# Two transformer blocks on one core: the second block's gate arithmetic placed beside its projection, its long convolution's norm as two chains

## What was changed

The gates are worked out inside the projection. TensorE transposes them after the first qk unit, into the bank of the last o unit. VectorE's part is taken in steps, one at the first value unit and one at each of the four o units, where it does one step of the 31 taps in place of two; ScalarE's part is taken at the four value units. Two tiles move: the offsets (MC) into the part of the constants that only the first block reads, the gates (GI, GM) into rows of QK that are written later. One copy of VectorE per direction falls away. The convolution's norm is two chains with rooms and banks of their own; the context's chain starts seven steps later. The mLSTM waits for the norm's reciprocal root and for the copy of the Fourier result, whose banks and tile it takes over.

```diff
@@ TensorE: project
-            stage_units(("qk", l), HH, HL)
+            unit(ids["qk", l][0], HH, HL)
+            gates(l)
+            stage_units(("qk", l), HH, HL, begun=1)
@@ TensorE: conv31_finish (one part per chain)
-            for t0, nt, _ in conv31_parts(ctx):
-                if t0 == 0:
-                    pe.wait_ge(DVE.sem, DVE.at("lo", ("conv31", l), TC, 1))
+            mean, var, room = conv31_room(t0)
+            if t0 == 0:
+                pe.wait_ge(ACT.sem, ACT.at("vf", l, TT // P - 1))
...
@@ TensorE: mlstm
-            pe.wait_ge(DVE.sem, DVE.at("gs", l))
-            pe.wait_ge(ACT.sem, ACT.at("fs", l))
+            for t0, nt in parts2(ctx):
+                pe.wait_ge(ACT.sem, ACT.at("c31_rs", l, t0))
+                pe.wait_ge(ACT.sem, ACT.at("four", l, t0, 1))
@@ block2, on TensorE, ScalarE and VectorE
-            rounds(fourier(l, ctx), conv31_finish(l, ctx))
-            gates(l)
+            rounds(fourier(l, ctx), *(later(0 if t0 else 7, conv31_finish(l, t0, nt)) for t0, nt in parts2(ctx)))
             mlstm(l, ctx)
@@ ScalarE: project
-            values = [value(l, i) for i in range(4)]
+            values, made = [value(l, i) for i in range(4)], gates(l)
             for i in range(4):
                 next(values[i])
                 if i:
                     next(values[i - 1])
+                next(made)
...
             for n, u in enumerate(ids["qk", l]):
                 w_hi(u + AHEAD)
+                if n == 1:
+                    gates_by_token(l)
@@ VectorE: project
+            made = gates(l)
             for name in ("four", "gate", "value", "o"):
-                for u in ids[name, l]:
+                for i, u in enumerate(ids[name, l]):
                     begin(u)
-                    some_taps()
+                    if (name, i) == ("value", 0):
+                        next(made)
+                    if name == "o":
+                        next(made)
+                    some_taps(1 if name == "o" else 2)
...
                 v.wait_ge(ACT.sem, ACT.at("evict", u))
+                if n == 4:
+                    v.wait_ge(PE.sem, PE.at("fs", l))
@@ VectorE: gates, per direction
-            scan(m, f, ALU.add)
-            v.tensor_copy(f, m)
-            v.tensor_tensor(g, g, f, ALU.subtract)
-            scan(m, g, ALU.max)
-            v.tensor_tensor(f, f, m, ALU.add)
+                scan(m, f, ALU.add, d)
+                v.tensor_tensor(g, g, m, ALU.subtract)
+                yield
+                scan(f, g, ALU.max, d)
+                v.tensor_tensor(m, m, f, ALU.add)
+                yield
```

More of the change, by code:

```diff
@@ L58 @@
 CONST = {}
-NCONST = _layout(CONST, [("ident", 128), ("blk", 128), ("attmask", 512), ("levels", 6 * 64), ("level0T", 128), ("lower", 128),
-                         ("upper", 128), ("upper_eq", 128), ("lower_eq", 128), ("c64", 128), ("s64", 128),
-                         ("sel", 512)])
+NCONST = _layout(CONST, [("ident", 128), ("upper_eq", 128), ("lower_eq", 128), ("c64", 128), ("s64", 128), ("sel", 512),
+                         ("blk", 128), ("attmask", 512), ("levels", 6 * 64), ("level0T", 128), ("lower", 128),
+                         ("upper", 128)])
 RW_LEVELS = 7
@@ L134, in fixed @@
         return nc.alloc_sbuf_tensor_at(name, list(shape), dt, offset=off)
-    const = fixed("const", [P, NCONST])
+    const_at = top[0]
+    const = fixed("const", [P, CONST["blk"][0] + 2 * TT])
     ones = fixed("ones", [P, P])
@@ L217, in build @@
     VT = nc.alloc_sbuf_tensor_at("VT", [P, 2, TT], F32, offset=tmpf_at)
[L218 to L222, removed]
+    GI = region("GI", G0 + 4 * TT, [4, 2, TT])
+    GM = region("GM", G0 + 6 * TT, [4, 2, TT])
+    MC = nc.alloc_sbuf_tensor_at("MC", [4, 2, TT], F32, offset=const_at + 4 * CONST["blk"][0])
+    GS = region("GS", B0 + 7040, [P, TT // P, 2, MH])
+    FS = region("FS", B0 + 7088, [P, TT // P, 2, MH])
+    sums = region("sums", B0 + 7136, [P, 32])
+    CT = region("CT", B0 + 2048, [P, 2, TC])
     WT = region("WT", B0 + 1664, [P, 2, 2, T])
@@ L396, in conv31_parts, with conv31_room @@
         return [(TC, T, TC + 30), (0, TC, 0)][:2 if ctx else 1]
+    def conv31_room(t0):
+        return (2, 3, tmpf[:, 2:4, :]) if t0 else (0, 1, CT)
     def hs(x, h, c):
@@ L808, in fourier, with conv31_finish @@
                     yield
-        def conv31_finish(l, ctx):
-            for t0, nt, _ in conv31_parts(ctx):
-                pe.wait_ge(DVE.sem, DVE.at("taps", l))
-                if t0 == 0:
-                    pe.wait_ge(DVE.sem, DVE.at("lo", ("conv31", l), TC, 1))
[L815 to L828, removed]
+        def conv31_finish(l, t0, nt):
+            mean, var, room = conv31_room(t0)
+            pe.wait_ge(DVE.sem, DVE.at("taps", l))
+            if t0 == 0:
+                pe.wait_ge(ACT.sem, ACT.at("vf", l, TT // P - 1))
+            for j in range(2):
+                m = pe.matmul(bank[mean][:, 0:nt], ones[:], CA[:, j, t0:t0 + nt], start=j == 0, stop=j == 1)
+            m.then_inc(PE.sem, PE.tick("c31_mean", l, t0))
+            yield
+            yield
+            for j in range(2):
+                pe.wait_ge(ACT.sem, ACT.at("c31_sq", l, t0, j))
+                m = pe.matmul(bank[var][:, 0:nt], ones[:], room[:, j, 0:nt], start=j == 0, stop=j == 1)
+            m.then_inc(PE.sem, PE.tick("c31_var", l, t0))
+            yield
@@ L830, in gates @@
         def gates(l):
-            for x, name in enumerate(("gates", "limits")):
+            pe.wait_ge(ACT.sem, ACT.at("o_out", l))
+            for x, (name, tile) in enumerate((("gates", GI), ("limits", GM))):
                 for b in range(TT // P):
                     for d in range(2):
-                        at = (2 * b + d) * MH
+                        at = ((x * TT // P + b) * 2 + d) * MH
                         if b == 0:
                             pe.wait_ge(DVE.sem, DVE.at(name, l, d))
-                        m = pe.transpose(bank[6 + x][:, at:at + MH], GI[:, 2 * x + d, b * P:(b + 1) * P],
+                        m = pe.transpose(bank[ids["o", l][-1] % SLOTS][:, at:at + MH], tile[:, d, b * P:(b + 1) * P],
@@ L838, in gates @@
                                          ident[0:4, 0:4])
-                m.then_inc(PE.sem, PE.tick(("gs", "fs")[x], l))
+            m.then_inc(PE.sem, PE.tick("fs", l))
         def offsets(l, i, parts):
@@ L1219, in mix, with to_tile @@
             residual(us, ("ffn", l, 1), True, SLOTS - AHEAD)
-        def to_tile(u, dst, func=ACTF.Copy):
+        def to_tile(u, dst, func=ACTF.Copy, done=None):
             w_hi(u + AHEAD)
@@ L1227, in to_tile @@
             for g, (bo, t0, nt) in enumerate(segs):
-                name = ("evict", u) if g == len(segs) - 1 else ()
+                name = (done or ("evict", u)) if g == len(segs) - 1 else ()
                 act.activation(dst[:, t0:t0 + nt], bank[u % SLOTS + bo][:, 0:nt], func).then_inc(
@@ L1284, in project @@
                     next(values[i - 1])
+                next(made)
             for q, u in enumerate(ids["o", l]):
-                to_tile(u, SO[:, q, :], ACTF.Sigmoid)
+                to_tile(u, SO[:, q, :], ACTF.Sigmoid, ("o_out", l) if q == 3 else None)
                 if q == 0:
@@ L1325, in fourier @@
                     yield
-        def conv31_finish(l, ctx):
-            for t0, nt, _ in conv31_parts(ctx):
-                yield
[L1330 to L1358, removed]
+        def conv31_finish(l, t0, nt):
+            _, var, room = conv31_room(t0)
+            yield
+            if t0 == 0:
+                act.wait_ge(PE.sem, PE.at("vf", l, TT // P - 1))
+            for j in range(2):
+                act.wait_ge(DVE.sem, DVE.at("c31_c", l, t0, j))
+                act.activation(room[:, j, 0:nt], CA[:, j, t0:t0 + nt], ACTF.Square).then_inc(
+                    ACT.sem, ACT.tick("c31_sq", l, t0, j))
+            yield
+            yield
+            act.wait_ge(PE.sem, PE.at("c31_var", l, t0))
+            rstd(room[:, 0, 0:nt], bank[var][:, 0:nt], 256, eps_col, "c31_rs", l, t0)
+            yield
+            for i in range(2):
+                y = CA[:, i, t0:t0 + nt]
+                act.wait_ge(DVE.sem, DVE.at("c31_y", l, t0, i))
+                act.activation(y, y, ACTF.Silu).then_inc(ACT.sem, ACT.tick("c31_silu", l, t0, i))
+                yield
+            for i in range(2):
+                act.wait_ge(ACT.sem, ACT.at("c31_silu", l, t0, i))
+                act.copy(HH[:, 6 + i, t0:t0 + nt], CA[:, i, t0:t0 + nt]).then_inc(
+                    ACT.sem, ACT.tick("hi", ("conv31", l), t0, i))
@@ L1363, in gates, with gates_by_token @@
             for j in range(4):
-                act.dma_start(GI[:, j // 2 + 2 * (j % 2), :], GR[4 * j:4 * j + 4, :]).then_inc(
+                act.dma_start((GI, MC)[j % 2][:, j // 2, :], GR[4 * j:4 * j + 4, :]).then_inc(
                     gates_in.sem, gates_in.tick(*(("gates", l) if j == 3 else ()), by=16))
+            yield
```

(112 more changed lines are left out.)

## The computation

```python
def mlstm_heads(z, w_qk_conv, b_gate):
    qk = dwconv(z[..., Q_OFF:V_OFF], w_qk_conv)                      # 3 taps
    ...
    gates = (z[..., G_OFF:G_OFF + N_GATES].reshape(b_, t_, 4, MLSTM_HEADS) + b_gate)
    fwd = (gates[0], jax.nn.log_sigmoid(gates[1]))
    bwd = (gates[2], jax.nn.log_sigmoid(gates[3]))
# mlstm_chunked works with cumulative sums of the log-sigmoids and running maxima,
# forward and backward, the context's tokens first
def fourier_mix(u):
    y = jnp.real(jnp.fft.fftn(uh, axes=(1, 3), norm='ortho'))
def conv_module(z, w_dw, b_dw, g_ln, b_ln):
    u = a * jax.nn.sigmoid(gt)
    u = dwconv(u, w_dw) + b_dw                                       # 31 taps
    return jax.nn.silu(layernorm(u, g_ln, b_ln))
```

## Baseline

| | before |
|---|---|
| median of three runs, us | 4232.32 |
| the profiled execution's own time, us | 4212.57 |
| span of the profile, us | 4211.3 |
| TensorE busy | 3767.0 us, 89% |
| TensorE weight load busy | 3087.7 us, 73% |
| VectorE busy | 2337.1 us, 55% |
| ScalarE busy | 1453.7 us, 35% |
| chain that ended last | PE 83%, DVE 8%, ACT 6%, DMA 2%, issue 1% |

### One profiled run, no edit

How to read it: one execution, slowest core, us unless ns; L and a number is a source line. 1 busy time by engine, 2 the same in 40 slices (tenths; PEclk the granted TensorE clock), 3 DMA queues, 4 the chain that set the end, 5 groups by cost and what they waited for, 6 DMA issues and landing times.

```text
span 4211.3 us, 45751 instructions
## 1 busy us (share of the span) xinstructions
PE 3767.0 (89%) x18548; PEld 3087.7 (73%) x18548; DVE 2337.1 (55%) x3907; ACT 1453.7 (35%) x2261; POOL 85.9 (2%) x124
## 2 busy tenths in 40 slices
PE   5999988899999999888999996679999969667998
PEld 3888677688878877776887783467888858455886
DVE  5566564488665655636785574445323366445344
ACT  3322452422242235423223424534212252444222
POOL 0000000000000000000000000000000000000000
PEclk8999999899999999989999997889999989888999
DMA  6665210266646633004553120011222212002332
GB/s 223 196 196 157 80 36 1 81 202 192 190 143 195 195 110 100 6 1 150 178 187 105 51 60 31 1 40 51 66 61 66 64 44 78 36 21 65 95 97 84
DMA packets 570833, 414.16 MB, mean 98 GB/s; under 512 B 10848, under 2 KB 535392, under 8 KB 569856
## 3 DMA queue, kind: packets, MB, share of 16 engines
q1 hardware_dynamic: 531680, 269.52, 21.9%
q0 software_dynamic: 32640, 125.84, 8.9%
q10 hardware_dynamic: 6304, 15.89, 1.0%
HBM read 407.95 MB, written 2.10 MB: 97 GB/s over the span
## 4 chain that ended last, share of the span: by engine, by line
PE 83%; DVE 8%; ACT 6%; DMA 2%; issue 1%; ACTq 0%; DVEq 0%
PE bank L450 24%; PE bank L451 24%; PE bank L452 24%; PE bank L889 2%; PE bank L620 1%; PE bank L862 1%; PE bank L804 1%; ACT L959 1%; PE bank L611 1%; ACT L961 1%; DVE OUT L1974 1%; DVE XC L1976 1%; DVE ada_dump L1548 1%; PE bank L536 1%; DVE WL L1530 0%
## 5 line engine op out<-in xcount | busy, mean ns | idle before, releaser
L450 PE MATMUL bank<-H1H,WH 128*128 128x512 f32 x1856 | 742.5, 400 | 80.5 <-DVE H1L L1599 43.7
L1530 DVE TENSOR_TENSOR WL<-stage,WH 128x1024 fp32r<-128x1024 f32 (+1 forms) x518 | 623.4, 1204 | 258.0 <-ACT WH L952 256.9
L451 PE MATMUL bank<-H1L,WH 128*128 128x512 f32 x1856 | 730.5, 394 | 0.0
L452 PE MATMUL bank<-H1H,WL 128*128 128x512 f32 x1856 | 729.9, 393 | 0.0
L952 ACT CAST WH<-stage 128x1024 fp32r<-128x1024 f32 (+1 forms) x518 | 534.8, 1033 | 554.0 <-DMA stage<-in_w_mlp 250.6
L450 PE MATMUL bank<-HH,WH 128*128 128x512 f32 (+1 forms) x1584 | 565.4, 357 | 43.3 <-DVE HL L1599 27.5
L451 PE MATMUL bank<-HL,WH 128*128 128x512 f32 (+1 forms) x1584 | 561.1, 354 | 0.0
L452 PE MATMUL bank<-HH,WL 128*128 128x512 f32 (+1 forms) x1584 | 559.8, 353 | 0.0
L451 PE MATMUL bank<-GL,WH 128*128 128x512 f32 (+1 forms) x1472 | 545.9, 371 | 0.0
L450 PE MATMUL bank<-GH,WH 128*128 128x512 f32 (+1 forms) x1472 | 545.7, 371 | 0.0
L452 PE MATMUL bank<-GH,WL 128*128 128x512 f32 (+1 forms) x1472 | 545.5, 371 | 0.0
(11 more groups left out here) (371 smaller groups left out, 3797.9 us busy)
## 6 DMA issues: line engine op xcount, KB each, us to landing
ada_w<-in_w_ada POOLq DMA_DIRECT2D x120, 1024.0 KB, 5.5
stage<-in_w_ffn_in SPq DMA_DIRECT2D x176, 512.0 KB, 3.9
stage<-in_w_mlp SPq DMA_DIRECT2D x128, 512.0 KB, 3.7
stage<-in_w_ffn_out SPq DMA_DIRECT2D x64, 512.0 KB, 3.9
stage<-in_w_in SPq DMA_DIRECT2D x46, 512.0 KB, 3.6
stage<-in_w_mix_in SPq DMA_DIRECT2D x40, 512.0 KB, 3.7
stage<-in_w_ffn_out SPq DMA_DIRECT2D x32, 384.0 KB, 3.2
stage<-in_w_mix_out SPq DMA_DIRECT2D x16, 512.0 KB, 5.4
```

Of the source, the lines that this page charges most:

```text
L450: pe.matmul(out, WH[:, s, k, :], hi[:, k, t0:t0 + nt], start=first and k == ks[0], stop=False)
L451: pe.matmul(out, WH[:, s, k, :], lo[:, k, t0:t0 + nt], start=False, stop=False)
L452: m = pe.matmul(out, WL[:, s, k, :], hi[:, k, t0:t0 + nt], start=False, stop=last and k == ks[-1])
L1530: v.tensor_tensor(WL[:, s, 0:kt], stage[:, s, 0:kt], WH[:, s, 0:kt].bitcast(F32), ALU.subtract).then_inc(DVE.sem, DVE.tick("w_lo", u))
```

## Timing with the edit

The edit saved 1.4% of the run time.

The changed kernel takes 4166.55 us (median of four runs, 4165.34 to 4168.07) against 4233.38 us (four runs, 4229.09 to 4234.96): the ratio is 0.9862, with a 95% interval of 0.9844 to 0.9879, 66.8 us less.

What follows compares the result with a forecast made beforehand. The prediction took the serial chain of the gates to set the end of both stretches between projection and mLSTM. Its terms, 30 + 30 + 6 - 3 - 1 = 62 us less, gave 4170 us, range 4156 to 4188.

Steps and rivals of the forecast that it cites:

- The start of the mLSTM: Between projection and mLSTM: without the gates' chain, the mLSTM starts 28 to 31 us earlier in layer 0, 28 to 32 in layer 1.
- its chain still follows the Fourier copies on ScalarE: Layer 0, ahead of the mLSTM: the context's reciprocal-root chain stays behind the Fourier copies, so no earlier end was expected.
- The clock: mLSTM's start: TensorE granted over half its clock, first four products about 1.9 us, not 3.75; 3 us per layer with scores.
- The price in the projection: Projection's qk units: transposes cost about 1.5 us per layer; VectorE's four steps of taps, some 9 us, end it 1 to 2 us late.
- the strongest way to the other side: Projection: VectorE falls behind, low parts come late, TensorE stands 4 us in each of 16 qk units; 4236 us; slower: 0.02.
- The sum: Whole kernel: 30 + 30 + 6 - 3 - 1 = 62 us less, 4170 us; faster by over 0.2%: 0.95.

## Afterwards

### Why the prediction was right in its number and wrong in a term

**The main cause.** The gates were a serial chain of 28 us behind the Fourier products and ahead of the mLSTM, in each of two layers, and TensorE had nothing to do beside it but the gates' own small transposes (3.0 of 28.1 us). The trace of before shows the gates' stretch of layer 0, then the whole way from the projection's last product to the first product with V in layers 0 and 1; the trace of after shows the same two ways (stretch, its length; busy us and instructions of TensorE, its weight load, VectorE, ScalarE, GpSimd; granted clock, DMA share, GB/s):

```profile
2571.90:2600.00 28.10, 3.03 (x24) 2.81 (x25) 14.71 (x16) 8.97 (x10) 0.00 (x0) 0.50 0.01 2
2525.80:2607.30 81.50, 42.76 (x150) 24.50 (x149) 29.11 (x44) 35.80 (x54) 0.00 (x0) 0.72 0.10 39
3592.70:3657.60 64.90, 32.56 (x109) 17.02 (x108) 25.21 (x34) 26.59 (x37) 0.00 (x0) 0.71 0.13 50
```

```profile
2530.70:2581.40 50.70, 39.14 (x126) 21.29 (x124) 15.89 (x31) 27.04 (x44) 0.00 (x0) 0.86 0.16 62
3574.70:3608.20 33.50, 26.19 (x85) 13.00 (x83) 9.89 (x17) 17.71 (x27) 0.00 (x0) 0.99 0.24 95
```

With the gates taken out, the way from the projection's last product to the first product with V fell from 81.5 to 50.7 us in layer 0 and from 64.9 to 33.5 us in layer 1: 30.8 + 31.4 = 62.2 us. With the gates moved and the norm left as one chain the kernel took 4165.0 us, the whole gain; with the norm as two chains and the gates left it took 4230.8 us, where the kernel before had 4221.9 us beside it (ratio 1.0014, interval 0.9995 to 1.0033). With a pause of about 30 us in the gates' place, put into the changed kernel, it took 4232.0 us, 65.4 us more than without the pause.

**The start of the mLSTM, right.** The prediction moved it up by 28 to 31 us in layer 0 and by 28 to 32 us in layer 1. The measured 30.8 and 31.4 us, to the first product with V, agree, and the step "its chain still follows the Fourier copies on ScalarE" held: in layer 0 the context's reciprocal root is what the mLSTM now waits for.

**The clock, wrong in sign.** The prediction said that TensorE, without the long gap, "should also be granted more than half its clock" and counted 3 us per layer. In layer 0 the first products still ran at 0.50 and took 3.75 us, although TensorE had been idle for only 4 of the 5 us ahead of them. In layer 1 they ran near the full clock, but nothing came of it. Windows of layer 1 (figures as above) before and then after: the first eight products, the 8.4 us behind them, and the whole mLSTM from its first to its last product with V:

```profile
3650.40:3657.60 7.20, 7.20 (x8) 2.54 (x9) 1.27 (x2) 3.62 (x6) 0.00 (x0) 0.50 0.00 1
3657.60:3666.00 8.40, 8.40 (x52) 6.35 (x51) 5.51 (x14) 3.37 (x6) 0.00 (x0) 1.00 0.00 0
3657.60:3749.70 92.10, 68.09 (x356) 49.21 (x355) 46.99 (x142) 48.50 (x101) 0.00 (x0) 0.89 0.00 1
```

```profile
3599.60:3608.20 8.60, 3.87 (x8) 1.34 (x8) 3.82 (x6) 6.57 (x11) 0.00 (x0) 0.98 0.00 0
3608.20:3616.60 8.40, 8.36 (x46) 6.87 (x47) 5.10 (x11) 3.73 (x7) 0.00 (x0) 0.82 0.00 0
3608.20:3704.20 96.00, 71.86 (x355) 52.11 (x356) 47.52 (x142) 49.62 (x103) 0.00 (x0) 0.84 0.00 1
```

After the change eight products are done in half the time (3.87 us busy, not 7.20), and then TensorE waits 4 us for the first weights, which ScalarE and VectorE make; the products behind them get 0.82 where they had 1.00. The run with the gates moved alone shows that the faster products bought nothing. There they took longer, and the wait for the weights was as much shorter; first that run, then the whole change:

```profile
3598.06 2.37 PE L860 MATMUL bank<-MC,const 4*128 4x512 f32 x4 [0.77 <-ACT tmpf L1337]
3600.36 3.78 PE L875 MATMUL bank<-QK 128*128 128x512 f32 x4
3605.93 2.09 PE L902 MATMUL bank<-VN,WT 128*128 128x129 f32 x8 [1.80 <-DVE WT L2186]
```

```profile
3600.36 1.95 PE L857 MATMUL bank<-MC,const 4*128 4x512 f32 x4 [0.77 <-ACT tmpf L1334]
3602.24 1.99 PE L872 MATMUL bank<-QK 128*128 128x512 f32 x4
3608.24 2.09 PE L899 MATMUL bank<-VN,WT 128*128 128x129 f32 x8 [4.02 <-DVE WT L2186]
```

The first product with V starts 7.87 us behind the first of the eight in the one and 7.88 us behind it in the other. From the first to the last product with V the mLSTM took 126.1 us for 124.6 in layer 0 and 96.0 us for 92.1 in layer 1: 5.4 us longer in all, not 6 us shorter. In layer 1 the idle time inside it is the same (24.1 us for 24.0), and TensorE is busy 3.8 us longer with the same products, at 0.84 where it had 0.89.

**The price in the projection, nearly right.** The transposes cost 1.8 us per layer (1.5 expected), and VectorE ended 0.8 us late in layer 0 (1 to 2 expected), full at 8.0 to 8.2 of 8.3 to 8.4 us per unit. TensorE never stood for VectorE's low parts of the weights, so the strongest way to the other side, TensorE standing for late low parts until the gain is lost, did not come. (That way's sum was off as well: 4 us in each of 16 units are 64 us, which with 4170 us make 4234 us, not 4236.)

**The sum.** The projection's stretch in layer 0 grew by 2.8 us, both ways to the mLSTM shrank by 62.2 us, the two mLSTMs grew by 5.4 us, the stretch from the first mLSTM to the second projection's end by 6.4 us (1.8 us of it transposes) and the end by 1.0 us: 62.2 - 2.8 - 5.4 - 6.4 - 1.0 = 46.6 us, the 1890.0 - 1843.4 us of block 2 in the first trace of either kernel. The prediction had 62 us, all of it in block 2: 15.4 us too much, of which 11.4 us are the clock's term (6 us gained on paper, mLSTMs 5.4 us longer in the trace). The medians fell by 61 to 67 us in two comparisons, so that the number came out right partly by luck: about 46 us are the change's in block 2, and the rest, 15 to 20 us, comes from longer executions of the kernel before, which the prediction did not speak of.

The 46 us are a little low for the gates themselves. Of the 6.4 us between the mLSTMs, the 4.6 us that are not transposes are missing in the run with the gates moved alone (862.6 us for that stretch, against 867.2 with the whole change and 860.8 before), which gained 51.7 us in block 2; and one of five traces of the kernel before has them too (866.0 us). Part of them is the clock. A stretch behind the first mLSTM, before and then after (figures as above):

```profile
2870.00:2900.00 30.00, 27.98 (x174) 24.68 (x174) 18.53 (x36) 20.90 (x41) 0.00 (x0) 1.00 0.25 70
2846.60:2876.60 30.00, 28.49 (x157) 25.19 (x158) 18.47 (x35) 20.54 (x39) 0.00 (x0) 0.89 0.25 70
```

The run with the gates alone is granted 1.00 there and that one trace of before 0.89. Whether the norm's second chain brings the loss on or chance does, no run separates.

**What stays open.** Traced executions of the kernel before between 4210 and 4228 us differ mainly in block 1's two mixers, 386 to 404 us together, where no instruction was changed; only some of block 1's constants lie at other places of the same tile. Twelve timed runs, eight of the changed kernel and four with the gates moved alone, lay between 4162.5 and 4168.7 us, too close together for a block 1 that is long in some of them, while the variant with a pause, whose constants lie as in the changed kernel, spread over 22 us again. So the place of the constants is not enough to hold the spread down. That the change, which acts later in the program, keeps executions from being long is measured; why, no run shows. Filling most of the gap of the kernel before with products whose result nothing reads did not do it (4225.8 us, 4210.8 to 4232.7), but 8 us of the gap stayed idle there, so that the idle gap itself is not ruled out.

### What to carry to other kernels

A serial chain of small operations between two stages costs its whole length while each of its engines looks nearly idle on average; find work of the stage ahead whose limit is another engine, and take the chain apart into steps beside it. Count the move by the start of the next stage, and do not add a gain for a warmer TensorE where the next stage waits for other engines anyway. Trace a kernel more than once before a difference of half a per cent is laid on a stage: here 15 to 20 us of a 61 to 67 us gain lay outside the block that was changed.

### What the runs showed of the hardware

The same program, on one core, took from 4209.6 to 4235.8 us with mean granted clocks from 0.942 to 0.935, and what the traces show of the difference came mainly from block 1's mixers, in which TensorE does products of 64 to 128 columns with pauses of 0.9 to 1.5 us (0.91 or 0.72 granted over the same 40 us). The Trainium skill (TensorE: Matmul & The Clock Gate, "What's actually happening") says that the watch kept on TensorE's activity does not start anew with a kernel, so that the slow start varies from run to run. The traces show a variation from run to run too, though in the middle of the kernel and not at its start, and 26 us are 0.6% of the time; that its cause is the one the page gives, no run shows.

The table load ahead of an activation took 1.28 us, and the activation began 1.29 us after the load's start (2570.35 to 2571.64 us). The Trainium skill (ScalarE: Activation LUTs, "What ACT_TABLE_LOAD costs") gives about 1283 ns for the load, which agrees, and about 1380 ns more for a drain with each switch, which these rows do not show.
